# The last 12 tokens of v in plain fp32 over four column groups, five weight slots, and a first chunk split in halves

### What does this kernel compute?

```python
def sgu_mixer(h, w_in, ln_g, ln_b, w_s, b_s, w_out):
    z = jax.nn.gelu(h @ w_in)                  # h: rms_norm(x), width 1024; w_in: 1024 x 4096
    u, v = jnp.split(z, 2, axis=-1)
    v = layer_norm(v, ln_g, ln_b)
    ...                                        # causal mix of v inside chunks of 128 tokens
    return (u * mixed) @ w_out, v
# every layer: x += mixer(rms_norm(x)); x += conv_ffn(rms_norm(x))
```

### What was edited?

The last 12 tokens get their own fp32 operand `xt` (12 columns), multiplied with the raw chunk; the eight row blocks of the contraction go to four column groups (PSUM rows 0, 32, 64, 96), which are added afterwards. The raw chunks have five slots throughout, and those of v are held until their products are done. The first chunk is split in two halves of 1024 columns. The row statistics stand behind the second v chunk. Small tables are loaded later. A first activation on ScalarE is issued ahead of the loads.

```diff
-TB = (0, WIN, N - 64)
+TB = (0, WIN, TAIL)
-TW = (128, 128, 64)
+TW = (128, 128, NL)
-RAW, SPLIT = 3, 3
+RAW, SPLIT = 5, 3
...
     def slot_of(q):
-    if q < PLAIN0:
-        return q % RAW
-    i = (q - PLAIN0) % (RAW + EXTRA)
-    return (PLAIN0 + i) % RAW if i < RAW else i
+    return q % RAW
...
+        def split_first_hi(act, half):
+            c = slice(1024 * half, 1024 * half + 1024)
+            if half == 0:
+                act.wait_ge(w_in[0], 16)
+            act.activation(wh[:, 0, c], raw[:, 0, c], ACT.Copy).then_inc((first_hi, w_hi)[half], 1)
+
+        def split_first_lo(dve, half):
+            c = slice(1024 * half, 1024 * half + 1024)
+            dve.wait_ge((first_hi, w_hi)[half], 1)
+            dve.tensor_tensor(wl[:, 0, c], raw[:, 0, c], wh[:, 0, c].bitcast(f32),
+                              sub).then_inc((first_lo, w_lo)[half], 1)
...
             def load(q):
                 before = chunk_before(q)
-                if before is None and slot_of(q) >= RAW:
-                    sp.wait_ge(products, TILE_END["out", KD - 1])
-                elif before is not None and plain_blocks(before):
+                if before is not None and (before < VCH or plain_blocks(before)):
                     sp.wait_ge(products, CHUNK_END[before])
                 elif before is not None:
                     sp.wait_ge(w_lo, split_index(before) + 1)
...
             def v_chunk(q):
-                weights_ready(q)
+                if q:
+                    weights_ready(q)
...
+                    if q == 0 and t == 0 and kk == 0:
+                        pe.wait_ge(first_lo, 1)
+                    if q == 0 and t == 0 and kk == 2:
+                        weights_ready(0)
                     if b == 0 and t == 2:
-                        pe.wait_ge(ends_in, k + 1)
+                        pe.wait_ge(ends_full, half + 1)
...
-                    pairs = ((xh[:, k, tok], high), (xh[:, k, tok], low), (xl[:, k, tok], high)) if t < 2 else \
-                        ((x_end(k), high), (x_end(k), low))
+                    if t < 2:
+                        for n, (a, w) in enumerate(((xh, high), (xh, low), (xl, high))):
+                            ins = pe.matmul(ps[:, bank, :], a[:, k, tok], w, start=k == 0 and n == 0, stop=k == 7 and n == 2,
+                                            skip_group_check=True)
+                    else:
+                        row = 32 * (k % 4)
+                        ins = pe.matmul(ps[row:row + NL, bank, :], xt[:, k, :], raw[:, q % RAW, 512 * kk:512 * kk + 512],
+                                        start=k < 4, stop=k >= 4, skip_group_check=True)
...
             for q in range(VCH):
                 v_chunk(q)
-                if q == 0:
+                if q == 1:
                     row_stats(0)
...
             def v_take(b):
                 act.wait_ge(products, TILE_END["v", b, 2])
                 if b:
                     act.wait_ge(v_gelu, 3 * b - 1)
-                act.activation(v_low, ps[64:128, (3 * b + 2) % 6, :], ACT.Copy).then_inc(v_half, 1)
+                for i in range(3):
+                    ins = act.activation(ends[:, i, :], ps[32 * i + 32:32 * i + 32 + NL, (3 * b + 2) % 6, :], ACT.Copy)
+                ins.then_inc(ends_in, 1)
...
-            tok_root()
-            act.wait_ge(rstd_tok, 1)
             for q in range(VCH):
                 split_hi(act, q + SPLIT)
+                if q == 1:
+                    tok_root()
+                    act.wait_ge(rstd_tok, 1)
                 if q % 2:
                     v_take(q // 2)
...
             def v_stat(b):
-                dve.wait_ge(v_half, b + 1)
-                dve.tensor_tensor(v_low, v_low, ps[0:64, (3 * b + 2) % 6, :], add).then_inc(v_added, 1)
+                dve.wait_ge(ends_in, b + 1)
+                dve.tensor_tensor(ends[:, 0, :], ends[:, 0, :], ps[0:NL, (3 * b + 2) % 6, :], add)
+                dve.tensor_tensor(ends[:, 1, :], ends[:, 1, :], ends[:, 2, :], add).then_inc(ends_first, 1)
+                dve.wait_ge(ends_first, b + 1)
+                dve.tensor_tensor(ends[:, 0, :], ends[:, 0, :], ends[:, 1, :], add).then_inc(ends_added, 1)
```

More of the change, by code:

```diff
@@ L45 @@
 PLAIN0, SPLIT1 = CHUNK0["q"], CHUNK0["up1"]
-EXTRA, PLAIN_UP = 2, 4
+PLAIN_UP = 4
 def plain_blocks(q):
@@ L203, in step_program @@
         eps = sb("eps", [128, 1])
+        table_set = sb("table_set", [128, 1])
         gains = sb("gains", [128, 4, KD])
@@ L225, in step_program @@
             mb = sb("mb", [128, 2, N], stack=s)
-            v_low = mb[0:64, :, :].rearrange("p a n -> p (a n)")[:, 0:512]
+            xt = sb("xt", [128, KD, NL], stack=s)
             with ExitStack() as s2:
                 wmask = sb("wmask", [128, WIN + NL], stack=s2)
+                ends = sb("ends", [NL, 3, 512], stack=s2)
             gh = sb("gh", [128, KS, N], f32r, s)
-            def x_end(k):
-                return gh[:, KS // 2 + k // 2, 128 * (k % 2):128 * (k % 2) + 128]
             with ExitStack() as s2:
@@ L242, in step_program @@
             xg = sb("xg", [128, KD, M], stack=s0)
-            extra = sb("extra", [128, EXTRA, CW], stack=s0)
             with ExitStack() as s:
@@ L283, in step_program @@
         ps = ctx.enter_context(nc.psum_tensor("ps", [128, 8, 512], f32))
-        w_in = [sem(f"w_in{i}") for i in range(RAW + EXTRA)]
+        w_in = [sem(f"w_in{i}") for i in range(RAW)]
         x_ld, gain_ld, ws_ld, bs_ld, table_ld, conv_ld, attn_ld = (
@@ L290, in step_program @@
         x_ld2 = sem("x_ld2")
+        first_hi, first_lo = sem("first_hi"), sem("first_lo")
         w_hi, w_lo = sem("w_hi"), sem("w_lo")
@@ L300, in step_program @@
         root_tok, rstd_tok = sem("root_tok"), sem("rstd_tok")
-        v_half, v_added = sem("v_half"), sem("v_added")
-        ends_in = sem("ends_in")
+        ends_full, ends_in, ends_first, ends_added = (
+            sem(n) for n in ("ends_full", "ends_in", "ends_first", "ends_added"))
         ws_masked, v_gelu, v_stats, v_aggr, ln_root, ln_rstd = (
@@ L331, in chunk_buffer @@
         def chunk_buffer(q):
-            slot = slot_of(q)
-            return raw[:, slot, :] if slot < RAW else extra[:, slot - RAW, :]
+            return raw[:, slot_of(q), :]
         def split_cols(q):
             return slice(0, CW - 128 * plain_blocks(q))
+        def split_first_hi(act, half):
[8 more added lines that the diff above has]
+                              sub).then_inc((first_lo, w_lo)[half], 1)
         def split_hi(act, q):
@@ L525, in _ @@
             sp.dma_start(x[:, 4:8, :], x_in[:, 4:8, :]).then_inc(x_ld2, 16)
-            for q in range(1, RAW):
+            for q in range(1, 3):
                 load(q)
@@ L529, in _ @@
             sp.dma_start(wmask[:, :], wmask_in).then_inc(ws_ld, 16)
-            load(RAW)
+            load(3)
             sp.dma_start(bs[:, :, :], bs_in.partition_broadcast(128)).then_inc(bs_ld, 16)
@@ L533, in _ @@
             ln_load(1)
[L534 to L544, removed]
+            load(4)
+            load(5)
+            for q in range(6, CHUNKS):
                 load(q)
@@ L549, in _ @@
                     ln_load(g)
+                if q == VCH + 4:
+                    sp.dma_start(conv[:, :, :, :, :], conv_in).then_inc(conv_ld, 16)
+                    sp.dma_start(past[:, :, :, :, :], past_in).then_inc(conv_ld, 16)
+                    sp.dma_start(table[:, :], table_in).then_inc(table_ld, 16)
+                if q == VCH + 6:
+                    for dst, src in ((rot[:, :, :], rot_in), (qk_gain[:, :], qk_gain_in),
+                                     (sinks[:, :], sinks_in.partition_broadcast(128)), (sink_rows[:, :], sink_rows_in),
+                                     (kc[:, :, :], cache_kt), (vc[:, :], cache_v)):
+                        sp.dma_start(dst, src).then_inc(attn_ld, 16)
+                    sp.dma_start(k_kept, cache_k_rows).then_inc(kv_out, 16)
+                    sp.dma_start(v_kept, cache_v_rows).then_inc(kv_out, 16)
                 if q == CHUNK0["out"] + 4:
@@ L552, in _ @@
                     sp.dma_start(v_rows, v[SM - TB[2]:SM - TB[2] + NT, 2, :]).then_inc(rows_out, 16)
-                if q == C_Q + RAW + EXTRA:
+                if q == C_Q + RAW:
                     sp.wait_ge(roped, 1)
@@ L594, in v_chunk @@
                     high, low = (w[:, q % SPLIT, 512 * kk:512 * kk + 512] for w in (wh, wl))
-                    pairs = ((xh[:, k, tok], high), (xh[:, k, tok], low), (xl[:, k, tok], high)) if t < 2 else \
-                        ((x_end(k), high), (x_end(k), low))
-                    for n, (a, w) in enumerate(pairs):
-                        ins = pe.matmul(ps[:, bank, :], a, w, start=k == 0 and n == 0, stop=k == 7 and n == len(pairs) - 1,
-                                        skip_group_check=True)
+                    if t < 2:
[6 more added lines that the diff above has]
+                                        start=k < 4, stop=k >= 4, skip_group_check=True)
```

(67 more changed lines are left out.)

### What did one profiled run look like?

One profiled execution on the slowest core, in us unless ns is written; L12 is line 12 of the kernel. 1 busy time (PEld: TensorE's weight loads), 2 busy tenths in 40 slices (PEclk: granted clock), 3 DMA queues, 4 the chain that ended last, 5 costly groups with the idle time before them and its releaser, 6 DMA issues.

```text
span 590.6 us, 10582 instructions; the slowest of 8 cores (586.5 to 590.6 us)
## 1 busy us (share of the span) xinstructions
PE 566.5 (96%) x4298; PEld 544.1 (92%) x4298; DVE 416.2 (70%) x688; ACT 283.0 (48%) x419; POOL 178.4 (30%) x194
## 2 busy tenths in 40 slices
PE   0999998999999999999999999999889999999998
PEld 0888898999999999999999999999768999999998
DVE  2645559999675699898989665535746699999310
ACT  4645452444545665656556445421544766564100
POOL 3800009775043114343433022221311333323100
PEclk9999999999999999999999999999879999999999
DMA  8787445764455355454545454564404797777880
GB/s 241 260 282 260 149 144 105 181 177 150 151 206 195 103 210 207 150 206 153 206 144 212 168 191 151 206 214 155 168 2 160 271 287 268 247 270 270 269 277 18
DMA packets 20593, 113.46 MB, mean 192 GB/s; under 512 B 2712, under 2 KB 6680, under 8 KB 7608
## 3 DMA queue, kind: packets, MB, share of 16 engines
q1 hardware_dynamic: 20544, 112.78, 56.6%
HBM read 111.40 MB, written 1.61 MB: 191 GB/s over the span
## 4 chain that ended last, share of the span: by engine, by line
PE 83%; DVE 10%; issue 3%; ACT 1%; DMA 1%; POOL 0%; SPq 0%; DVEq 0%; POOLq 0%; ACTq 0%
PE ps L655 17%; PE ps L646 16%; PE ps L649 14%; PE ps L650 14%; PE ps L599 11%; PE ps L652 8%; DVE wl L356 4%; DVE u L1085 2%; DVE v L1064 2%; DMA raw<-stream 1%; DVE u L1070 1%; ACT wh L348 1%; PE ps L760 1%; PE ps L791 1%; DVE mb L1079 1%
## 5 line engine op out<-in xcount | busy, mean ns | idle before, releaser
L356 DVE TENSOR_TENSOR wl<-raw,wh 128x2048 fp32r<-128x2048 f32 (+1 forms) x71 | 160.3, 2257 | 69.4 <-ACT wh L348 69.4
L655 PE MATMUL ps<-xs,wl 128*128 128x268 f32 (+1 forms) x776 | 206.4, 266 | 0.0
L348 ACT ACTIVATE wh<-raw 128x2048 fp32r<-128x2048 f32 (+1 forms) x71 | 130.6, 1840 | 112.0 <-PE ps L655 84.6
L649 PE MATMUL ps<-xs,wh 128*128 128x268 f32 x512 | 147.7, 288 | 0.0
L655 PEld LDWEIGHTS ps<-xs,wl 128*128 128x128 f32 x776 | 146.8, 189 | 0.0
L650 PE MATMUL ps<-xs,wh 128*128 128x268 f32 x512 | 146.6, 286 | 0.0
L649 PEld LDWEIGHTS ps<-xs,wh 128*128 128x128 f32 x512 | 96.4, 188 | 0.1
L650 PEld LDWEIGHTS ps<-xs,wh 128*128 128x128 f32 x512 | 96.4, 188 | 0.1
L1385 POOL COPY a_ring<-past 128x4 f32<-128x4 f32 x44 | 45.6, 1041 | 73.5 <-DVE fs L1176 73.3
L652 PE MATMUL ps<-xs,wh 128*128 128x280 f32 x264 | 66.8, 342 | 0.0
L1352 POOL TENSOR_TENSOR v<-v,lngb 128x768 f32<-128x768 f32 x16 | 44.9, 2803 | 69.3 <-DVE v L1064 66.9
(11 more groups left out here) (171 smaller groups left out, 1017.7 us busy)
## 6 DMA issues: line engine op xcount, KB each, us to landing
raw<-stream SPq DMA_DIRECT2D x84, 1024.0 KB, 6.0
extra<-stream SPq DMA_DIRECT2D x16, 1024.0 KB, 6.7
lngb<-ln_in SPq DMA_DIRECT2D x8, 256.0 KB, 7.4
x<-x_in SPq DMA_DIRECT2D x2, 536.0 KB, 7.6
bs<-bs_in SPq DMA_DIRECT2D x1, 1072.0 KB, 12.8
wsr<-ws_in SPq DMA_DIRECT2D x1, 560.0 KB, 15.4
y_out<-x SPq DMA_DIRECT2D x8, 70.0 KB, 4.3
table<-table_in SPq DMA_DIRECT2D x1, 516.0 KB, 18.5
```

Source lines behind the costliest of these rows:

```text
L348: act.activation(wh[:, i % SPLIT, c], chunk_buffer(q)[:, c], ACT.Copy).then_inc(w_hi, 1)
L356: dve.tensor_tensor(wl[:, i % SPLIT, c], chunk_buffer(q)[:, c], wh[:, i % SPLIT, c].bitcast(f32), sub).then_inc(w_lo, 1)
L649: pe.matmul(o, high, hi[:, k, c], start=k == 0, stop=False, skip_group_check=True)
L655: ins = pe.matmul(o, low, hi[:, k, c], start=False, stop=k == K - 1, skip_group_check=True)
```

### What were the times without the change?

| | |
|---|---|
| time, median of 3 runs (range) | 592.58 us (592.38 to 592.61) |
| span of the profiled execution, slowest core | 590.6 us |
| spans of the 8 cores in it | 586.5 to 590.6 us |
| busy: TensorE, its weight loads | 566.5 us (96%), 544.1 us (92%) |
| busy: VectorE, ScalarE, GpSimd | 416.2 us (70%), 283.0 us (48%), 178.4 us (30%) |
| chain that ended last | PE 83%, DVE 10%, issue 3%, ACT 1%, DMA 1% |
| TensorE busy from 15 to 87 us | without a gap |
| TensorE busy from 87 to 110 us | 20.49 of 23.00 us, VectorE 23.00 |
| TensorE busy from 420 to 470 us (attention) | 46.30 of 50.00 us, granted clock 0.86 |
| HBM | 191 GB/s over the span |

### What was predicted before the run?

TensorE was taken to bound the kernel where the change acts (14.4 to 77.9 us). Sum: 592.6 - 2.1 (halved chunk) - 7.3 (column groups) + 1.3 (additions) + 1 (later statistics) = 585.5 us, range 581.5 to 589.5.

### Faster or slower?

Change in run time: +0.24%.

The changed kernel is slower: 594.1 us against 592.7 us for the kernel before (medians of 27 runs each), ratio 1.0024, 95% interval 1.0017 to 1.0032. Measured again on another occasion it took 594.4 us against 592.7 us, ratio 1.0032 (1.0015 to 1.0049).

What follows compares the result with a forecast made beforehand.

Steps and rivals of the forecast that it cites:

- TensorE starts 2.1 us earlier by the halved first chunk: Start of the v stage: TensorE can start after half of each part of the first weight chunk's split, 2.1 us earlier.
- The plain products over four column groups save 7.3 us, as the groups overlap: v stage, last tokens: 64 matmuls (14.9 us) give way to 32 plain fp32 ones in eight overlapping rounds (7.6 us).
- Three copies and three additions behind the last v tile cost 1.3 us: Ahead of the last tokens' GELU: copies hide behind a weight split, additions (three instead of one) cost about 1.3 us.
- The statistics come one chunk later, so chunk 4's banks may come free late, 0 to 3 us, say 1: v stage: statistics behind chunk 4's split on ScalarE may delay the first GELUs, which free chunk 4's banks; 1 us counted.
- Five slots load earlier, but later stages keep TensorE fully busy, so they only feed the v stage: Weight loads: five slots instead of three only feed the faster v stage; no term of their own in the sum.
- The strongest way to the other side: groups that do not overlap, 604.7 us: v stage: without overlap the 32 products take 27.8 us, 12.9 more than those replaced; 604.7 us; chance of slower overall 0.06.

### Why was the prediction wrong?

Forecast was a gain of 7 us, to 585.5 us; measured was a loss of 1.4 us, to 594.1 us. The main cause is ScalarE's order around chunk 4 (the fifth 1 MB of weights). ScalarE rounds chunk 4 (its split) before it takes the first v tiles out of PSUM with their GELUs, and TensorE needs those PSUM banks for chunk 4. Chunk 4 lands late, at 38.9 us on the slowest core, since the 1 MB of the mixing's bias and the first layer norm loads are ahead of it in the queue; ScalarE idles 10.7 us for it. GELUs behind a late split were there before the change too. The change added the token statistics, which had stood ahead of the split, and two copies between the two: the first GELU is done at 45.3 us instead of 41.6 us (means of the cores), while TensorE, now faster, arrives at 42.1 us and waits 3.6 us in the mean. With the statistics and the first GELUs both ahead of the split, TensorE waited for a GELU on no core, and the kernel took 600.8 us where the kernel before took 605.65 us on the same occasion; with chunk 4 loaded ahead of the bias instead, it was the same (601.1 us).

The second cause is the small loads (tables, convolution weights, attention inputs), which the change moved into the start of the mixing. Moved on behind the mixing, they alone gave 604.6 us beside the same 605.65 us. By the longest span of cores 0 to 3 the two are closer: 592.8 us before, 589.8 us with the new order, 590.6 us with the loads moved on, 586.8 us with both. On the other occasion, with both mended, the kernel took 586.0 us against 592.7 us for the kernel before (ratio 0.988), and the changed one beside it 594.4 us. That this is near the forecast of 585.5 us does not confirm its sum: the order mended goes beyond the one forecast.

Point by point:

- *TensorE starts 2.1 us earlier by the halved first chunk.* Right: 12.3 us instead of 14.4 us, mean of the cores.
- *The plain products over four column groups save 7.3 us, as the groups overlap.* Right: eight of them take 1.84 us, so 32 take 7.4 us where 64 products took 14.9 us. By the estimate of 0.87 us for one of 512 columns alone, four groups ran 3.8 times as fast as one (the estimate is scaled from 0.237 us for 139 columns in the last stage before the change; no run has one group alone). The Trainium skill, "TensorE: Matmul & The Clock Gate", section "Why this matters for your kernels", says that outputs in distinct groups of 32 PSUM partitions run at once, 2.38 times as fast with three; the trace agrees.
- *Three copies and three additions behind the last v tile cost 1.3 us.* Right in kind behind the last tile: from the last v product to the first mixing product it is 14.9 us instead of 13.9 us, 1.0 us more. That the copies hide was wrong at chunk 4: there they take 1.8 us instead of 0.6 us between the split and the first GELU, 1.2 of the 3.7 us by which that GELU is later.
- *The statistics come one chunk later, so chunk 4's banks may come free late, 0 to 3 us, say 1.* This is the step that failed first: the mechanism was right, the term was mis-sized. The wait for the GELUs was 1.7 to 5.7 us, mean 3.6 us over eight cores. And the sum had no price for what follows a pause: on four of the cores TensorE then worked 3.2 to 6.3 us at the lower clock level; on core 4, 24 products took 8.72 us instead of 5.6 us. At half speed that is worth 1.1 us in the mean of the eight. Together 4.7 us, most of the 5.4 us that v lacks (9.4 us expected there without this term, 4.0 us found). In the kernel before TensorE reached chunk 4 only at about 25.9 + 96 x 0.232 = 48 us, when the first GELU had been done since 42.2 us (core 1): the faster v stage ate a slack of 6 us, and without that the later GELUs would, by this estimate, have cost nothing.
- *Five slots load earlier, but later stages keep TensorE fully busy, so they only feed the v stage.* The step put the loads at nothing, and left out that the same edit moved about 1.5 MB of small loads from 20 to 37 us into the start of the mixing. There the layer norm gains came late, and GpSimd waited 8.4 to 12.0 us for them. Nor does TensorE bound the mixing: VectorE does, with 54.91 of 55.70 us before. GpSimd's late multiplications fell on its normalising of v, which took 16.0 to 20.6 us instead of 12.9 us, and the mixing took 58.3 us instead of 56.0 us. With these loads moved behind it the normalising took 12.9 us and the mixing 55.9 us, the slots unchanged.
- *The strongest way to the other side: groups that do not overlap, 604.7 us.* It did not happen; the way to the other side was the term that the sum set at 1 us, and two that it lacked, the clock behind the pause and the moved loads.

How 9 us become a loss: at the end of the mixing the mean core is still 0.6 us ahead (146.4 against 147.0 us), but the cores, which were within 1.5 us of each other, are now 6.6 us apart, and the last of them is 2.0 us behind (149.7 against 147.7 us). The time is that of the slowest core. Over the timed runs of the second measurement the mean core was 1.2 us slower (590.0 against 588.8 us) and the slowest 1.9 us (592.8 against 590.9 us). About 1 us of the mean is lost later, between the last down product of the first layer and the end (205.0 us against 203.9 us in the profiled runs). That stretch holds the attention, where half-clock stretches add up to 10.6 us for each core instead of 7.2 us; with both causes mended it is 204.7 us with 9.8 us. Whether the change causes that or only shifts the attention in time was not tested and stays open.

### What carries over to other kernels?

An engine's order is a promise that everything ahead lands in time: before a stage is made faster, compare for each wait when its releaser is done with when the faster engine will be there, and ask what stands ahead of the releaser in its own engine's order, and when that one's data lands. A small load that is moved is not free where it goes: look at what is in the queue behind it, and which engine sets the pace there. And a pause of TensorE can cost more than its length, as here on four of eight cores; and on eight cores the one with the longest pause sets the time, so a mean gain can be a loss.

### What did the runs show of the hardware?

- Plain fp32 products of 12 stationary and 512 moving columns in four column groups took 0.23 us each (1.84 us for eight), the same as one fp32r product of 128 stationary columns (0.232 us).
- At the very start, where TensorE had not run yet, products of 512 columns came 0.43 us apart (12.40, 12.83 us) and from 16.1 us on 0.23 us apart (16.11, 16.34 us): in the kernel before the slow pace lasted from 14.4 to 20.1 us, 5.7 us, and here from 11.8 to 16.1 us, 4.3 us.
- Idle stretches in v put TensorE on the lower level on some cores and not on others: core 1, with 3.2 us of waiting in two pieces, kept clock 1.00 between 41 and 65 us, while core 0 with 5.2 us in one piece had 0.86.
- A wait of 2.6 us ahead of the first mixing product, with TensorE at work before it, was followed by the lower level on five of eight cores (with both causes mended); one of 1.6 us in the same place, in the kernel before, on none.
- VectorE's normalising steps (`tensor_scalar` on 128x256 fp32) took 1.04 us for three while GpSimd stood still and 4.17 us while GpSimd multiplied.
